# Prompt attention by pairs of heads: 64-row score products, sums in 64-column halves

## The chip, the cores and the metric

One core of a Trainium2 chip runs the kernel. A core has TensorE (PE, matrix products, with the loads of its stationary operand shown as PEld), VectorE (DVE), ScalarE (ACT), GpSimd (POOL) and SyncE (SP, which issues most of the transfers); each works through its own instructions in order, and they wait for one another through counting semaphores. The metric is the device time of one execution in microseconds (us): the median of the runs, lower is better.

## The reference

One inference step of a decoder layer for a prompt of 512 tokens and a sample group of 8 sequences x 8 tokens with 256 past tokens each, all in 32-bit floats. A combined projection of x feeds three mixers: a short gated convolution, dilated window attention (12 heads of 64 in three groups, the groups merged per head by their softmax denominators), and NSA attention (8 query heads, 2 key heads, three branches: compressed blocks, selected blocks, window, each a softmax of its own times a sigmoid gate). Their outputs are gated, mixed, normalised, and followed by a mixture of 16 experts. With these sizes a prompt head of the dilated kind is one softmax over the three groups' keys together; an NSA head is three. What the change touches is, for one head, one block of 128 queries and one list of keys:

```
s = (q @ k.T) * 64**-0.5 + bias[distance]      # masked keys: bias -1e30
p = exp(s - max(s)) ;  p = p / sum(p)          # NSA: one softmax for each branch, times its gate
y = p @ v
```

## The kernel before

The kernel writes each engine's instructions out by hand. PE first does the projections (to line 992), then prompt attention, sample attention, the gates and branches (line 883), and the experts (lines 1217, 1229). PSUM has 8 banks of 512 columns.

Prompt attention runs over 48 units (line 155), each one head and one block `qt` of 128 queries: 16 dilated ones and 32 NSA ones (4 heads `j` x 4 blocks x 2 key heads `g`). A turn below means the four blocks of one pair of dilated heads or of one `j`: eight units. A unit has three segments of keys (`segments`, line 176): dilated 128 x min(2, qt+1), 128 x (qt+1), 128 x (qt+1); NSA 31 compressed keys and twice 128 x (qt+1). For each unit:

- ACT puts the head's 64 query rows into a 128-row buffer `q_pad` whose other rows are zero (`put_queries`, line 1363), so that a score product can use all 128 rows of the keys, where two heads lie one above the other (`scores`, lines 1013 and 1018; banks 0 to 3 in turn).
- DVE adds the bias to each segment and takes its maximum (`biased_scores`, line 1661), then the joint maximum (dilated, line 1666) or a clamp of the three (NSA, line 1668).
- ACT takes exponentials with row sums (line 1408): one for the whole row (dilated) or three (NSA).
- DVE makes the factors (lines 1677 to 1682) and scales the probabilities (line 1685).
- PE transposes them by tiles of 128 keys, four tiles to a bank, banks 4 and 5 in turn (`turn`, line 1044), ACT copies each bank (line 1427), and PE multiplies with the values into 64 of 128 rows of bank 6 or 7 (`sums`, line 1085). DVE copies those out (lines 1694, 1697).

An fp32 product takes PE two passes (two MATMUL records), a transpose one. PE runs one loop over units u (from line 1129): scores(u), turn(u-2), sums(u-3). ACT goes take_turned(u-2), exponentials(u), put_queries(u+2); before take_turned(0) it builds the sample's queries (`build_queries`, line 1386), 20 small copies, which wait for two memsets on POOL (lines 2032, 2033). DVE goes biased_scores(u), take_sums(u-4), scale_probs(u-1).

Sample attention comes in two halves of four sequences. For each sequence 1792 columns of cached keys are loaded (`load_keys`, line 716, three buffers in turn) and turned by PE (`turn_keys`, line 1061) and copied by DVE (line 1738), four banks to a sequence; then scores (lines 1023, 1032), and sums with loaded values (lines 1100, 1114). SP issues the loads of sequences 0 and 1 before prompt attention, 2 and 3 when the last prompt scores are done, and 4 to 7 behind values.

Of the kernel before, what the change touches and what calls it, by code (L numbers as in the profile page):

```python
# [10 lines left out]
ALU = mybir.AluOpType  # L11
# [62 lines left out]
def shape_constants():  # L74
# [3 lines left out]
    unseen = np.where(end <= query, 0.0, NEG).astype(np.float32)  # L78
# [76 lines left out]
def attention_units():  # L155


    dil = [("dil", 2 * c + r, qt) for c in range(2) for qt in range(QT) for r in range(2)]
    nsa = [("nsa", (g, j), qt) for j in range(4) for qt in range(QT) for g in range(2)]
    return dil + nsa  # L160
# [11 lines left out]
UNITS = attention_units() + sample_units()  # L172
N_DIL, N_PROMPT = QT * 4, QT * 12
# [28 lines left out]

def begins_half(u):

    return u < len(UNITS) and UNITS[u][0] == "sdil"


def fill_plan():

    fills = []  # L210
    for u in range(len(UNITS) + 3):
# [3 lines left out]
        if begins_half(u):  # L215
            half = UNITS[u][1]
            fills += [("keys", 4 * half + n, f) for n in range(4) for f in range(4)]
# [5 lines left out]
FILLS = fill_plan()  # L223

# [29 lines left out]
def bass_hybrid_decoder_step_kernel(nc, A, C, O):  # L254
# [10 lines left out]
    f_owner, f_act, f_dve = owners([(k, (w, f)) for k, w, f in FILLS], lambda k, a: k == "probs")  # L265
# [14 lines left out]
    with ctx:  # L280
# [59 lines left out]
        q_pad = [view(41464 + 384 * r, 3, P) for r in range(2)]  # L340
# [4 lines left out]
        sum_rows = view(46296, 256)  # L345
# [59 lines left out]
        u_last = view(52720, 4, 18)  # L405
        stat = [[view(52792 + 16 * i + 4 * j, 3) for j in range(4)] for i in range(2)]
# [21 lines left out]
        x_in = sems("x_in", NT)  # L428
        const_in = sem("const_in")
# [19 lines left out]
        q_pad_zeroed = sem("q_pad_zeroed")  # L449
        q_put = sem("q_put")  # L450
# [16 lines left out]
        res_in, late_in, ple_in = sems("res_in", NT), sem("late_in"), sem("ple_in")  # L467
# [105 lines left out]
        def probs_of(u, s, a, w):  # L573

            o = first_column(UNITS[u], s) + a
            return (probs if u < N_PROMPT else sample_probs)[u % 3][:, o:o + w]
# [6 lines left out]
        def load_new_dil_values(eng, n):  # L583
            eng.dma_start(new_dil_v[n % 4][0:TNEW], vtok[n * TNEW:(n + 1) * TNEW, QT, 0:768]).then_inc(new_dil_v_in[max(0, n // 2 - 1)], 16)

# [49 lines left out]
        def _(sp):  # L635
# [101 lines left out]
            load_keys(0)  # L737
            load_keys(1)

            sp.wait_ge(score_read, 3 * N_DIL)  # L740
# [11 lines left out]
            load_nsa_values(0)  # L752

            sp.wait_ge(scored, 3 * N_PROMPT)
            sp.wait_ge(turned, fill_at["probs", N_PROMPT - 3, len(key_tiles(UNITS[N_PROMPT - 3])) // 4] + 1)
            load_keys(2)
            load_keys(3)
            sp.wait_ge(score_read, 3 * N_PROMPT)
# [5 lines left out]
            for n in range(4, 7):  # L764
                load_keys(n)
            sp.wait_ge(summed, N_PROMPT)
            load_nsa_values(4)
            load_keys(7)
            sp.wait_ge(summed, N_PROMPT + 1)
# [17 lines left out]
            sp.wait_ge(scored, 3 * (N_PROMPT + 4))  # L787
# [20 lines left out]
            for i in range(NT):  # L808
                sp.dma_start(res[0:token_rows(i), i, :], x_rows(i)).then_inc(res_in[i], 16)
# [68 lines left out]
        def _(pe):  # L878
# [116 lines left out]

            def scores(u):
# [7 lines left out]
                if u < N_PROMPT:  # L1004
                    pe.wait_ge(q_put, u + 1)
                for s, w in enumerate(widths):
# [4 lines left out]
                    if kind == "dil":  # L1011
                        end = (qt + 1) * P
                        mm = nc.tensor.matmul(dst[:, 0:w], q_pad[h % 2][:, s, :], kT[:, 2 * s + h // 2, end - w:end],  # L1013
                                              start=True, stop=True)
                    elif kind == "nsa":
                        g, j = h
                        keys = kcT[:, 0:w] if s == 0 else kT[:, 5 + s, 0:w]
                        mm = nc.tensor.matmul(dst[:, 0:w], q_pad[g][:, 0, :], keys, start=True, stop=True)  # L1018
                    elif kind == "sdil":
# [44 lines left out]
            def sums(u):  # L1064
# [8 lines left out]
                if kind in ("dil", "nsa"):  # L1073
                    r0 = h % 2 * DH if kind == "dil" else h[0] * DH
                    start = (qt + 1) * P - segments(UNITS[u])[0]
                    for x, (s, a, w) in enumerate(tiles):
                        if kind == "dil":
                            key = a + (start if s == 0 else 0)
                            vals = vtok[:, key // P, s * 256 + h * DH:s * 256 + h * DH + DH]
                        elif s == 0:  # L1080
                            vals = vcp[0:w, h[0] * DH:h[0] * DH + DH]
                        else:
                            c = (SEL_V, WIN_V)[s - 1] + h[0] * DH
                            vals = vtok[:, a // P, c:c + DH]
                        mm = nc.tensor.matmul(dst[r0:r0 + DH, 0:P], vals, pT_u[0:w, x, :],  # L1085
# [1095 lines left out]
```

## Time and profile before

| | us |
|---|---|
| median of 3 runs (lowest, highest) | 1548.4 (1546.01, 1549.52) |
| span of the profiled execution | 1542.6 |
| that execution's PE / DVE / ACT / POOL busy | 1457.6 / 391.8 / 236.8 / 105.1 |

The span runs from the first to the last instruction of one profiled execution; the runs' times hold some 6 us more around it. Busy time is the union of an engine's records; a PE record includes the emptying of the array, so that two products in line overlap in the records. "Granted clock" is the mean share of TensorE's full clock (2.4 GHz; the other level is 1.2 GHz) in a stretch.

### The profile page before, as it was taken

Reading aid. Unit: us, or ns where it says so; the run is one execution under the profiler, and the core shown is the slowest. Engines: PE = TensorE matmul, PEld = TensorE weight load, DVE = VectorE, ACT = ScalarE, POOL = GpSimd, SP = SyncE. Lnnn points to the kernel's source line nnn. Section 1 sums busy time; section 2 is a strip of 40 time slices with the busy share of each in tenths; the row PEclk is TensorE's granted clock in tenths of the full one; section 3 lists DMA queues with packets and bytes.
Section 4 is the critical chain, followed back from the end, with each engine's and each line's share of the span. In section 5 each row is a group of like instructions: output and inputs, shape, how many; then the busy total and the mean of one; then the engine's idle time right before and its main releaser. Section 6 shows DMA issues by size and latency. Waiting matters only on the chain.

```text
span 1542.6 us, 15347 instructions
## 1 busy us (share of the span) xinstructions
PE 1457.6 (94%) x5945; PEld 941.5 (61%) x5945; DVE 391.8 (25%) x1144; ACT 236.8 (15%) x641; POOL 105.1 (7%) x152
## 2 busy tenths in 40 slices
PE   7999999999799998799999999989989999999963
PEld 4777567777577775567777776464434444444421
DVE  1120012010566776401010100532221111111107
ACT  1001000000566663100000000010010000000001
POOL 1000000010300002100000000000200000000022
PEclk8999999999899999759999999979999999999987
DMA  9954133411301005646202002550079999999632
GB/s 269 105 102 118 64 125 109 111 36 68 127 4 52 1 1 152 214 137 183 110 0 82 0 1 100 201 194 1 15 274 331 349 336 326 331 346 336 214 106 106
DMA packets 121207, 221.19 MB, mean 143 GB/s; under 512 B 19088, under 2 KB 58832, under 8 KB 120981
## 3 DMA queue, kind: packets, MB, share of 16 engines
q1 hardware_dynamic: 106806, 181.78, 35.3%
q0 software_dynamic: 14336, 38.52, 9.8%
q8 instruction: 43, 0.70, 0.2%
q14 instruction: 22, 0.18, 0.0%
HBM read 194.40 MB, written 24.27 MB: 142 GB/s over the span
## 4 chain that ended last, share of the span: by engine, by line
PE 91%; DVE 3%; DMA 2%; issue 1%; ACT 1%; SPq 1%; POOL 0%; POOLq 0%; DVEq 0%
PE ps L883 33%; PE ps L1217 14%; PE ps L509 10%; PE ps L1229 7%; PE ps L1085 5%; PE ps L933 4%; PE ps L1018 3%; PE ps L971 2%; PE ps L1044 2%; PE ps L1114 2%; PE ps L1013 2%; PE ps L1180 1%; PE ps L1211 1%; PE ps L1100 1%; PE ps L1061 1%
## 5 line engine op out<-in xcount | busy, mean ns | idle before, releaser
L883 PE MATMUL ps<-arena 128*128 128x288 f32 x2080 | 510.4, 408 | 0.5 <-DVE arena L1705 0.5
L883 PEld LDWEIGHTS ps<-arena 128*128 128x128 f32 x2080 | 396.9, 191 | 110.5 <-DVE arena L1705 0.7
L1217 PE MATMUL ps<-arena 128*128 128x512 f32 x512 | 226.8, 596 | 1.9 <-DVE arena L1902 1.9
L1217 PEld LDWEIGHTS ps<-arena 128*128 128x128 f32 x512 | 96.7, 192 | 117.9 <-issue 117.9
L509 PE MATMUL ps<-arena 128*128 128x512 f32 (+3 forms) x456 | 151.8, 545 | 1.7 <-DVE arena L1862 1.7
L509 PEld LDWEIGHTS ps<-arena 128*128 128x128 f32 (+1 forms) x456 | 66.9, 173 | 83.0 <-issue 82.0
L1229 PE MATMUL ps<-arena 128*128 128x512 f32 x256 | 112.6, 593 | 0.9 <-DVE arena L1905 0.9
L1085 PE MATMUL ps<-arena 128*64 128x128 f32 (+1 forms) x600 | 80.9, 280 | 4.4 <-ACT arena L1427 4.4
L1229 PEld LDWEIGHTS ps<-arena 128*128 128x128 f32 x256 | 47.5, 190 | 55.2 <-issue 54.0
L1661 DVE CUSTOM_DVE_ANT_0 arena<-ps,arena 128x31 f32<-128x31 f32 (+4 forms) x162 | 63.3, 406 | 64.2 <-PE ps L1018 28.2
L1408 ACT ACTIVATE arena<-arena 128x31 f32<-128x31 f32 (+10 forms) x126 | 68.2, 542 | 42.8 <-DVE arena L1666 42.2
L1085 PEld LDWEIGHTS ps<-arena 128*64 128x64 f32 (+1 forms) x600 | 63.7, 137 | 17.6 <-issue 12.0
L1427 ACT COPY arena<-ps 31x128 f32<-31x128 f32 (+6 forms) x160 | 51.5, 379 | 85.0 <-PE ps L1044 84.7
L933 PE MATMUL ps<-arena 128*128 128x384 f32 (+1 forms) x192 | 63.9, 494 | 0.0
L1464 ACT ACTIVATE arena<-ps 128x576 f32<-128x576 f32 x24 | 15.6, 651 | 261.7 <-PE ps L883 261.7
L1044 PE MATMUL ps<-arena 128*128 128x128 f32 (+3 forms) x344 | 51.6, 284 | 4.3 <-ACT arena L1427 3.2
L1044 PEld LDWEIGHTS ps<-arena 128*128 128x128 f32 (+3 forms) x344 | 40.2, 140 | 23.6 <-issue 13.4
L933 PEld LDWEIGHTS ps<-arena 128*128 128x128 f32 x192 | 36.3, 190 | 26.6 <-issue 10.0
L1861 DVE TENSOR_TENSOR arena<-arena,ps 128x576 f32<-128x576 f32 x16 | 12.1, 754 | 152.3 <-PE ps L883 152.3
L1018 PE MATMUL ps<-arena 128*128 128x31 f32 (+4 forms) x192 | 50.2, 398 | 0.0
L1685 DVE TENSOR_SCALAR arena<-arena 128x31 f32<-128x31 f32 (+10 forms) x126 | 42.1, 384 | 1.9
L1931 DVE TENSOR_TENSOR arena<-arena,ps 128x512 f32<-128x512 f32 x16 | 11.0, 688 | 106.2 <-PE ps L1217 106.2
(227 smaller groups left out, 955.6 us busy)
## 6 DMA issues: line engine op xcount, KB each, us to landing
arena<-expert_w_gate_dram SPq DMA_DIRECT2D x16, 2048.0 KB, 9.4
arena<-expert_w_up_dram SPq DMA_DIRECT2D x16, 2048.0 KB, 8.7
arena<-expert_w_down_dram SPq DMA_DIRECT2D x16, 2048.0 KB, 9.8
arena<-w_in_dram SPq DMA_DIRECT2D x12, 1024.0 KB, 13.2
arena<-w_in_dram SPq DMA_DIRECT2D x7, 1536.0 KB, 7.9
y_d<-arena POOLq DMA_DIRECT2D x16, 512.0 KB, 8.4
arena<-w_in_dram SPq DMA_DIRECT2D x3, 2048.0 KB, 15.5
arena<-cache_dil_w_dram SPq DMA_DIRECT2D x22, 256.0 KB, 3.5
```

The source lines that it names most:

```text
L509: return lambda k: nc.tensor.matmul(product_rows(n, i, h)[:, 0:w], lhs(k)[:, i * P:i * P + m], rhs(k, h), start=(k == 0), stop=(k == chunk ...
L883: mm = nc.tensor.matmul(bank(n, b)[:, 0:HALF], lhs(k), rhs[:, k, b * HALF:(b + 1) * HALF], start=(k == 0), stop=(k == chunks - 1))
L933: mm = nc.tensor.matmul(bank(n, 0)[0:m, 0:w], xT[:, k, i * P:i * P + m], slot[:, k, :], start=(k == 0), stop=(k == KC - 1))
L1018: mm = nc.tensor.matmul(dst[:, 0:w], q_pad[g][:, 0, :], keys, start=True, stop=True)
L1044: mm = nc.tensor.transpose(turn_bank(n)[0:w, x * P:(x + 1) * P], probs_of(u, s, a, w), ident)
L1085: mm = nc.tensor.matmul(dst[r0:r0 + DH, 0:P], vals, pT_u[0:w, x, :], start=(x == first), stop=(x == final))
L1217: mm = nc.tensor.matmul(ps[:, 2 + j, :], xgT[s][:, k, :], w[:, k, :], start=(k == 0), stop=(k == KC - 1))
L1229: mm = nc.tensor.matmul(ps[:, 5 + h, :], hT[:, k, :], w[:, k, 512 * h:512 * h + 512], start=(k == 0), stop=(k == 3))
L1408: last = nc.scalar.activation(seg, seg, ACT.Exp, bias=neg_max[:, s:s + 1], accum_out=total[:, s:s + 1])
L1427: last = nc.scalar.copy(probsT[u % 2][0:w, 4 * f + x:4 * f + y, :], turn_bank(n)[0:w, x * P:y * P].rearrange("p (a q) -> p a q", q=P))
L1661: ins = v.tensor_tensor_reduce(probs_of(u, s, 0, w), ps[:, (3 * u + s) % 4, 0:w], table(u, s, w), 1.0, -3e38, ALU.add, ALU.max, top[:, s:s ...
L1685: last = v.tensor_scalar(seg, seg, scale[:, s:s + 1], None, ALU.mult)
```

## The change

Two heads of a pair (rows 0 to 63 and 64 to 127 of the same query and key tensors) are now worked on together, in 24 pairs (`PAIRS_P`) instead of 48 units. The scores are two products of 64 rows straight from `qT` and `kT`, so `q_pad` and its copies go. Transposes fill a bank with two tiles of both heads; the sums write one head to rows 0 to 63 and the other to rows 64 to 127 of a bank, and DVE copies both at once. The signs are turned (queries and biases negative, minimum for maximum, exponentials with scale -1), so that NSA needs no clamp; the gate goes into the scaling. Exponentials, scaling, transposes and sums signal for each segment or each bank. POOL builds the sample's queries instead of ACT. The probabilities' and the copied tiles' room (`pair_probs`, `ring`) now lies where cached keys 0, 1 and 2 go, so those loads move. In the diff, cut below, `pair_scores` to `pair_sums` and the first loop over v are PE's, the second loop over v is ACT's, and `pair_biased`, `pair_scale` and the loop over x are DVE's.

```diff
-        probs = [view(o, 1280) for o in (42232, 35832, 37112)]
+        pair_probs = [view(o, 2, 1280) for o in (46336, 35832, 38904)]
+        ring = [view(41464 + 512 * i, 4, P) for i in range(RING)]
...
         k_cache = [view(o, 1792) for o in (46592, 48384, 41464)]
...
+def pair_fills(v):
...
+    tiles = key_tiles(PAIRS_P[v])
+    if PAIRS_P[v][0] == "nsa":
+        return [tiles[:1]] + [tiles[x:x + 2] for x in range(1, len(tiles), 2)]
+    return [tiles[x:x + 2] for x in range(0, len(tiles), 2)]
...
-            load_keys(0)
-            load_keys(1)
...
-            sp.wait_ge(score_read, 3 * N_DIL)
+            sp.wait_ge(pair_read, 6 * N_DIL)
...
+            sp.wait_ge(turned, pair_turned(N_PAIRS - 3))
+            load_keys(0)
+            load_keys(1)
...
+            sp.wait_ge(pair_read, 6 * N_PAIRS)
             sp.wait_ge(keys_kept, 1)
             for n in range(1, 4):
                 load_nsa_values(n)
             for n in range(4):
                 load_new_nsa_values(n)
...
+            sp.wait_ge(pair_summed, len(PAIR_FILLS))
+            load_keys(2)
+            load_nsa_values(4)
+            for n in range(3, NSEQ):
                 load_keys(n)
...
+            def pair_scores(v, first, end):
...
+                for x in range(first, end):
+                    s, r = x // 2, x % 2
+                    n, w = 6 * v + x, widths[x // 2]
+                    if n >= 4:
+                        pe.wait_ge(pair_read, n - 3)
+                    rows = slice(r * DH, r * DH + DH)
...
+                    nc.tensor.matmul(ps[:, n % 4, 0:w], query, keys, start=True, stop=True).then_inc(pair_scored, 1)
+            def pair_turn(v, f):
+                n = fill_at["pair", v, f]
+                if n >= 2:
+                    wait_emptied(pe, f_owner, n - 2, act_turned, dve_turned)
...
+                for x, (s, a, w) in enumerate(part):
+                    pe.wait_ge(pair_scaled, pair_steps(v) + (2 if joint else 2 * s + 2))
+                    for r in range(2):
+                        mm = nc.tensor.transpose(turn_bank(n)[0:w, (2 * x + r) * P:(2 * x + r + 1) * P],
+                                                 pair_seg(v, r, s, a, w), ident)
+                mm.then_inc(turned, 1)
...
+            def pair_sums(v, f):
...
+                fill_emptied(pe, "pair", v, f)
...
+                        mm = nc.tensor.matmul(dst[r * DH:r * DH + DH, 0:P], vals, part[0:w, 2 * x + r, :],
...
+            pair_scores(0, 0, 4)
+            for v in range(N_PAIRS + 1):
+                if v < N_PAIRS:
+                    pair_scores(v, 4, 6)
+                if v + 1 < N_PAIRS:
+                    pair_scores(v + 1, 0, 4)
+                if v == N_PAIRS:
+                    turn_keys(0)
+                    turn_keys(1)
+                if v:
+                    fills = len(pair_fills(v - 1))
+                    for f in range(fills + 2):
+                        if f < fills:
+                            pair_turn(v - 1, f)
+                        if f >= 2:
+                            pair_sums(v - 1, f - 2)
+            turn_keys(2)
+            turn_keys(3)
...
+            for v in range(N_PAIRS + 1):
+                if v < N_PAIRS:
+                    pair_exponentials(v)
+                if v:
+                    take_pair(v - 1)
...
+            def pair_biased(v):
...
+                for s, w in enumerate(segments(PAIRS_P[v])):
+                    for r in range(2):
...
+                        dve.wait_ge(pair_scored, n + 1)
...
+                        nc.vector.tensor_tensor_reduce(v_out, ps[:, n % 4, 0:w], pair_table(v, r, s, w), 1.0, CLAMP,
+                                                       ALU.add, ALU.min, top[:, r, s:s + 1]).then_inc(pair_read, 1)
+                if PAIRS_P[v][0] == "dil":
+                    dve.wait_ge(pair_read, 6 * v + 6)
+                    nc.vector.tensor_reduce(least, top, AX_X, ALU.min).then_inc(pair_max, 1)
...
+            def pair_scale(v):
...
+                dve.wait_ge(pair_exp, pair_steps(v + 1))
...
+                link(nc.vector.tensor_scalar(total, total, TINY, None, ALU.max))
+                link(nc.vector.reciprocal(scale, total))
+                for s, w in enumerate(widths):
+                    for r in range(2):
...
+                        nc.vector.tensor_scalar(seg, seg, scale[:, r, s:s + 1], gate, ALU.mult, ALU.mult).then_inc(pair_scaled, 1)
...
+            for x in range(N_PAIRS + 1):
+                if x < N_PAIRS:
+                    pair_biased(x)
+                if x >= 2:
+                    take_pair_sums(x - 2)
+                if x == N_PAIRS:
+                    take_keys(0)
+                    take_keys(1)
+                if x:
+                    pair_scale(x - 1)
+            take_keys(2)
+            take_keys(3)
+            take_pair_sums(N_PAIRS - 1)
```

Not shown: the exponentials (dilated: one for each head over the whole row, after `pair_max`; NSA: one for each segment and head, after that segment's `pair_read`), POOL's 20 copies of queries ahead of its gate transfers, and the residual's load, which now counts on another semaphore.

## Rows read from the trace of the kernel before

**Rows 1.** The page's parts 1 and 4: busy time; shares of the chain.
```profile
PE 1457.6 (94%) x5945; PEld 941.5 (61%) x5945; DVE 391.8 (25%) x1144; ACT 236.8 (15%) x641; POOL 105.1 (7%) x152
...
PE 91%; DVE 3%; DMA 2%; issue 1%; ACT 1%; SPq 1%; POOL 0%; POOLq 0%; DVEq 0%
```

**Rows 2.** By stretch: length; busy PE, PEld, DVE, ACT, POOL; granted clock; DMA share; GB/s.
```profile
393.00:406.79 13.79, 7.04 (x31) 5.61 (x31) 6.07 (x32) 9.98 (x32) 4.33 (x7) 0.79 0.64 216
...
406.79:442.05 35.26, 34.78 (x211) 27.03 (x212) 19.50 (x77) 21.11 (x43) 3.64 (x7) 0.94 0.05 15
442.05:474.64 32.59, 32.11 (x212) 25.18 (x212) 20.92 (x89) 20.10 (x53) 0.00 (x0) 1.00 0.20 63
...
505.62:536.59 30.97, 30.41 (x193) 22.29 (x194) 22.67 (x113) 20.78 (x80) 0.00 (x0) 1.00 0.00 1
...
588.50:600.50 12.00, 8.65 (x57) 5.88 (x57) 9.44 (x16) 0.00 (x0) 0.94 (x2) 1.00 0.71 196
600.50:617.30 16.80, 16.51 (x196) 10.50 (x196) 7.39 (x38) 7.20 (x29) 3.24 (x11) 1.00 0.44 132
617.30:636.30 19.00, 10.72 (x64) 7.64 (x62) 9.82 (x16) 0.00 (x0) 5.76 (x10) 0.73 0.88 268
636.30:684.20 47.90, 47.00 (x281) 32.21 (x281) 11.03 (x54) 9.59 (x36) 0.00 (x0) 0.61 0.38 123
```

**Rows 3.** The chain that ended last, prompt attention: start us, us, what.
```profile
419.60 0.87 PE ps L1044 x8
...
512.01 1.37 PE ps L1085 x10
513.38 2.14 PE ps L1018 x6
...
528.87 2.25 PE ps L1085 x18
```

**Rows 4.** The chain again: sample scores in two 64-column halves, half 0.
```profile
602.96 1.16 PE ps L1032 x12
```

**Rows 5.** DVE's groups by shape, 395 to 588: busy us, mean ns of one.
```profile
L1661 DVE CUSTOM_DVE_ANT_0 arena<-ps,arena 128x512 f32<-128x512 f32 x24 | 16.6, 692 | 6.9 <-PE ps L1018 5.0 <-PE ps L1013 1.9
L1661 DVE CUSTOM_DVE_ANT_0 arena<-ps,arena 128x384 f32<-128x384 f32 x24 | 13.0, 556 | 2.9 <-PE ps L1013 1.2 <-PE ps L1018 0.8
...
L1685 DVE TENSOR_SCALAR arena<-arena 128x384 f32<-128x384 f32 x20 | 8.1, 439 | 0.1
L1697 DVE COPY arena<-ps 64x128 f32<-64x128 f32 x28 | 8.0, 285 | 0.4
L1685 DVE TENSOR_SCALAR arena<-arena 128x31 f32<-128x31 f32 x32 | 7.7, 241 | 1.1
...
L1680 DVE RECIPROCAL arena<-arena 128x3 f32<-128x3 f32 x32 | 5.6, 176 | 1.1
```

**Rows 6.** ACT's groups by shape, 395 to 588.
```profile
L1427 ACT COPY arena<-ps 128x512 f32<-128x512 f32 x27 | 14.9, 584 | 17.3 <-PE ps L1044 17.3
...
L1408 ACT ACTIVATE arena<-arena 128x1280 f32<-128x1280 f32 x4 | 5.5, 1370 | 0.1
```

**Rows 7.** Instructions in order of time, 384 to 410: start us, us, [idle before].
```profile
394.95 0.29 DVE L1661 CUSTOM_DVE_ANT_0 arena<-ps,arena 128x128 f32<-128x128 f32 x1 [2.01 <-ACT arena L1382]
...
399.73 1.38 POOL L2032 MEMSET arena<- 128x1536 f32 x1 [6.61 <-DMA kv_sample_out<-arena]
...
401.81 3.04 ACT L1394 COPY arena<-arena 64x64 f32<-64x64 f32 x12 [3.52 <-POOL arena L2033]
...
406.79 1.54 PE L1085 MATMUL ps<-arena 128*64 128x128 f32 x6 [4.39 <-ACT arena L1427]
```

**Rows 8.** SP's issues of one sequence's keys; below, a transfer's time, page part 6.
```profile
582.59 1.50 SPq L570 DMA_DIRECT2D arena<-cache_dil_w_dram  x3
...
585.36 1.48 SPq L714 DMA_DIRECT2D arena<-cache_nsa_kv_dram  x2
...
arena<-cache_dil_w_dram SPq DMA_DIRECT2D x22, 256.0 KB, 3.5
```

More of the change, by code:

```diff
@@ L77, in shape_constants @@
     end = np.arange(PROMPT_CMP)[None, :] * CMP_STRIDE + CMP_BLOCK - 1
-    unseen = np.where(end <= query, 0.0, NEG).astype(np.float32)
+    unseen = np.where(end <= query, 0.0, -NEG).astype(np.float32)
     ramp = np.zeros((P, 52), np.float32)
@@ L210, in fill_plan @@
     fills = []
+    for v in range(N_PAIRS):
+        if v == N_PAIRS - 1:
+            fills += [("keys", n, f) for n in range(2) for f in range(4)]
+        fills += [("pair", v, f) for f in range(len(pair_fills(v)))]
+    fills += [("keys", n, f) for n in range(2, 4) for f in range(4)]
     for u in range(len(UNITS) + 3):
@@ L214, in fill_plan @@
             fills += [("probs", u - 2, f) for f in range((tiles + 3) // 4)]
-        if begins_half(u):
-            half = UNITS[u][1]
-            fills += [("keys", 4 * half + n, f) for n in range(4) for f in range(4)]
+        if u and begins_half(u):
+            fills += [("keys", 4 * UNITS[u][1] + n, f) for n in range(4) for f in range(4)]
         if u >= 4 and UNITS[u - 4][0] == "sdil":
@@ L223 @@
 FILLS = fill_plan()
+RING = 4
+PAIR_FILLS = [x for x in FILLS if x[0] == "pair"]
 def later_tasks():
@@ L1010, in scores @@
                     dst = ps[:, seg % 4, :]
[L1011 to L1019, printed above, removed]
+                    if kind == "sdil":
                         o = 272 + 528 * (s - 1) if s else 0
@@ L1072, in sums @@
                 first, final = 0, len(tiles) - 1
[L1073 to L1085, printed above, removed]
-                                              start=(x == first), stop=(x == final))
-                elif kind == "sdil":
+                if kind == "sdil":
                     for i, count in ((0, 64),) if h == 0 else ((1, 32), (2, 32)):
@@ L1348, in _ @@
                     c = a + (6 if kind == "nsa_q" else 0)
-                    last = nc.scalar.mul(halves(qT[:, c]), pair(n)[:, :, 0:HALF], SCALE)
+                    last = nc.scalar.mul(halves(qT[:, c]), pair(n)[:, :, 0:HALF], -SCALE)
                 elif kind == "dil_k":
@@ new lines, in take_pair @@
+            def take_pair(v):
+                for f, part in enumerate(pair_fills(v)):
+                    n, x = fill_at["pair", v, f], ring_at["pair", v, f]
+                    act.wait_ge(turned, n + 1)
+                    if x >= RING:
+                        act.wait_ge(pair_summed, x - RING + 1)
+                    w, wide = part[0][2], 2 * len(part)
+                    nc.scalar.copy(ring[x % RING][0:w, 0:wide, :],
+                                   turn_bank(n)[0:w, 0:wide * P].rearrange("p (a q) -> p a q", q=P)).then_inc(act_turned, 1)
```

278 lines of the change are left out of this document (167 added, 111 removed).

## The prediction

> **What bounds the kernel now.** I read the page's engine shares and the shares of its chain first [rows 1]: TensorE (PE) is busy 94% of the 1542.6 us and 91% of the chain runs through it, so any time that TensorE gives up can count, unless what it then waits for lasts as long. The change touches only the attention, so I cut that part into stretches [rows 2]: from the end of the projections to the first prompt sums (393.0 to 406.8), two turns of the dilated heads (35.3 and 32.6), four turns of the NSA heads (31.0 each; one turn is eight units), then the sample: turning the cached keys of half 0 (12.0), half 0 (16.8), the keys of half 1 (19.0), half 1 (47.9). In an NSA turn PE is busy 30.4 of 31.0, VectorE (DVE) 22.7, ScalarE (ACT) 20.8. The others have room, but not much: with half of PE's work gone they are the longer ones.
>
> Then the chain inside an NSA turn [rows 3]. It stays on PE and gives prices. Sums of 10 passes take 1.37 and of 18 passes 2.25, so a pass of 128 columns is 0.11, and 0.27 is left over in each unit: three changes of the shape in use (to the 31-row tile, to the 128-row tiles, to the scores), 0.09 each. Eight transposes are 0.87, 0.11 each. The scores of a unit with two 512-column products are 2.14; without the two short passes of 0.11 that is 0.96 a product.
>
> **What PE saves.** An NSA turn has 48 value tiles, 96 passes, 10.5 us; its scores, 5368 columns in two passes each, are about as much (a pass of 128 is 0.11). Two heads side by side would halve both: 10.5 us a turn. A dilated turn saves 11.8 (108 passes of sums, as much of scores). If PE simply shrank, prompt attention would lose 42 + 24 = 66 us. For the column halves the trace has the case itself: twelve passes of sample scores in two 64-column halves take 1.16 us, of which eight have 264 columns and would take 0.22 each one after the other, 1.8 together [rows 4]. So column halves overlap. Row halves appear nowhere in this trace; their cost lies between nothing saved and half saved, and I take half, the value nearest to the column rows.
> The Trainium skill (TensorE: Matmul & The Clock Gate, Part 3) says of row tiles too that they run concurrently; no row here shows it, and the sum below would be the same by it.
>
> **What takes PE's place.** The old loop worked on unit u-2 and u-3 while scoring u, with 48 units; a wait for one engine was covered by another unit's work. The new PE order for pair v is: last two scores of v, first four of v+1, then transposes and sums of v-1, interleaved. I followed one step of the widest kind (scores 512 wide, the pair being turned 384 wide), each length a mean from a row [rows 5, 6]:
> - the last two scores side by side until DVE starts: 1.05
> - DVE adds the bias to both, 2 x 0.69 = 1.38. PE's scores of v+1 wait for these reads, so they hide here
> - DVE copies the older pair's sums out (0.29), then two small operations on the row sums (maximum with TINY, reciprocal), 0.18 each: 0.65
> - DVE scales the compressed segment for both heads and the next one, 2 x 0.24 + 2 x 0.44 = 1.36; only then do PE's long transposes have data
> - PE: 12 transposes x 0.11 = 1.32, 7 tile pairs of sums x 0.22 = 1.54, seven changes of shape x 0.09 = 0.63: 3.49. ACT's copies (0.58 for four tiles) hide beside them.
> Together 7.9 us. The other three steps of a turn come by the same addition, with 1.04 ns less per column (the slope of the two bias rows): 7.5 (128 wide, turning a 512 pair), 5.2, 6.2. A turn is 26.8 us instead of 31.0. So PE's 10.5 us are mostly paid back as waits: per pair, DVE's bias adds, statistics and scaling now stand in line with PE's work. What the change takes from DVE in a turn (16 of 24 small operations on row sums, all 8 clamps, 4 of 8 copies of sums: 24 x 0.18 + 4 x 0.29, some 5 us) is in this sum already, since the line counts only what remains. ACT's query copies go too; they were on no path except at the start.
>
> Dilated pairs have one maximum for three segments, so ACT's exponentials cannot start before the last score is read: in the widest step 1.05 + 1.38 + 0.25, then two exponentials of 1.37, 5.4 us in, and ACT's tile copies of v-1 are queued behind them [rows 6]. With two fills of transposes waiting for those copies the step is 9.3; the others come to 9.0, 5.2 and 7.3. A turn is 30.8, against 35.3 and 32.6.
> The Trainium skill (TensorEngine Tiling (Array Packing), section PSUM Bottleneck) says that tiling speeds up TensorE but not the emptying of PSUM. It speaks against the 66 us of a PE that simply shrinks, and the line above agrees with it: 3.4 of its 7.9 us are DVE's; the sum stays as it is.
>
> **The start.** Today ACT builds the sample's queries in front of its first tile copy: 20 copies, from 401.8 on, of which 12 alone take 3.0 us, after waiting 3.5 for POOL, whose memsets wait for a store to land. PE stands still for 4.4 us until ACT has copied [rows 7]. The change gives the copies to POOL, where they delay only the small gate transfers and the new keys, needed 150 us later: nothing, by that cover. DVE's first bias add stays at 394.95, since the gates come first [rows 7]; ten bias adds later (6 x 0.29 and 4 x 0.42) the second pair is read, so its step counts from about 397.8. Before, the same point was 406.8: 9.0 us.
>
> **The sample, where some is lost.** The first two key loads used to lie ready from 407 on. Their room now holds probabilities, so they start when pair 21 is turned, some 9 us before PE wants them. One sequence's keys take 4.25 us to issue (from 582.59 to the end of the issue that begins at 585.36) and some 3 more to land [rows 8]: in time for the first, 1 to 3 us late for the second, with value loads beside it; I take 2. Turning keys 0 and 1 costs 6 (half of the 12.0), and DVE takes them before it scales the last pair, whose scaling, transposes and sums (6.3) wait behind. Then the third load starts only when the last sum is done, because its room is the ring's: key 2 lands 7 us later, key 3 behind one value load at 14, both are turned by 17. On SP this wait stands in front of all later loads. Half 0 then costs 11.4 (16.8 less two prompt units' sums of 2.25 and eight transposes), the keys of half 1 13.4 instead of 19.0 (keys 4 to 6 have landed; key 7 waits for 4 to be turned).
> Sum: 397.8 + 2 x 30.8 + (4 x 26.8 - 7.5) = 559.1, where the last pair begins; + 6 + 6.3 + 2 = 573.4, end of the prompt; + 17 + 11.4 + 13.4 = 615.2, where half 1 begins. Before, it began at 636.3: 21.1 us gained. From this I take 4: PE now stands idle some 7 us for key 2, and the granted clock fell where keys were awaited and stayed down behind (1.00 in half 0, 0.73 in the keys of half 1, 0.61 in half 1 [rows 2]); half 0 at the lower level would cost 0 to 8 more. Half 1 and all behind it I leave as they are.
> The span becomes 1542.6 - 17.1 = 1525.5. The median of the runs is 5.8 above the profiled span; with that, 1531 us.
>
> **Rivals.**
> - Row halves do not overlap. Each step then waits up to 0.4 longer, less where DVE's add covers it: 0.3 x 23 = 7 us, 1539. For it: no row. Against it: the column rows.
> - The lower clock (slower). The new stage has PE waiting in every step, up to 1.5 us at a time, and streams a little over half the time, where before it was full. At the start, with PE busy 7.0 of 13.8 us, the clock had a mean of 0.79; while the keys of half 0 were turned, with PE busy 8.7 of 12.0, it stayed at 1.00 [rows 2]. A prompt stage wholly at 1.2 GHz would double 15.8 us of streaming a turn and 17.7 a dilated one; some 0.7 of that lies on the line, 66 us: 1597. It decides from about a quarter of the stage on; half gives 1564. For it: half 1, at a mean of 0.61 though PE was busy 47.0 of 47.9. Against it: the waits among those keys did no harm.
> - The gain goes in the sample: both halves at the low clock and key loads in the way of one another, 12 to 17 us more, 1545 to 1548. For it: 8 key sets and the values now share one stretch. Against it: DMA had share 0.44 to 0.88 there.
> - Engines overlap better than my line: dilated turns at 22 and NSA turns near 20.5, PE's halves saved in full, 42 us more, 1490. For it: DVE's 22.7 less 5 and ACT's 20.8 less its query copies are shorter than that. Against it: each wait named above is in the program order of one engine.
>
> **Chances.** Forecast 0.55 (1520 to 1542), row halves 0.10, low clock 0.17, lost in the sample 0.10, better overlap 0.08. A measurement can tell 0.2%, 3 us. Faster: 0.54 + 0.09 + 0.08 + 0.03 = 0.74; same 0.06; slower: the clock case and a little of the sample case, 0.20. The range 1508 to 1564 holds the forecast, the row and sample cases, the mild third of the clock case and the near part of the last, a little over 8 in 10.
>
> **What would show it.** Prompt sums beginning near 400 instead of 406.8; an NSA turn near 27 us with PE waiting for DVE's scaling; score passes of the two heads starting together (if not, the row rival); granted clock 1.00 between 410 and 560 (if not, the clock rival); PE idle for keys 2 and 3 after the last prompt sum. I am wrong if PE stays full in the prompt stage, or if the turns stay at 31.

## The result, and the profile after

The changed kernel takes 1552.7 us (median of 20 runs, 1548.7 to 1559.3) against 1547.4 for the kernel before in runs beside it: ratio 1.0035, 95% interval 1.0025 to 1.0046. It is slower by 0.35%, and the interval lies clear of no change. 1531 and faster was forecast; the sign was wrong, and the time lies inside the range of 1508 to 1564.

The profiled execution has a span of 1551.3 (before: 1542.6). The medians differ by 5.3: the execution profiled before was a faster one of its kernel. (Each run listed with its span takes 1.6 to 1.8 us longer than the span, not some 6; the rest of the 5.8 between median and span before was that execution.) 2.3 of the 8.7 us arose ahead of the change: DVE's first bias add of the attention starts at 397.24, before at 394.95 [rows 7]. In the other executions of the changed kernel and its variants it starts between 394.0 and 397.8, so it need not be the change's doing.

The page's parts 1 and 4, the lines that answer to [rows 1]:

```profile
PE 1431.0 (92%) x5945; PEld 911.7 (59%) x5945; DVE 362.6 (23%) x1004; ACT 216.7 (14%) x529; POOL 110.1 (7%) x171
...
PE 87%; DVE 6%; DMA 2%; SPq 2%; issue 2%; ACT 1%; POOL 0%; POOLq 0%; DVEq 0%; ACTq 0%
```

PE lost 27 us of work, and none of it came out at the end: PE's part of the chain fell from 91% to 87%, DVE's rose from 3% to 6%, SP's queue's from 1% to 2%.

By stretch (length; busy PE, PEld, DVE, ACT, POOL with counts; granted clock; DMA share; GB/s), as in [rows 2]. The cuts are the first scores of pairs 0, 4 (dilated), 8, 12, 16, 20 and 23 (NSA), then the first turned key, the last prompt sum, half 0, the keys of half 1, half 1 to the end of attention:

```profile
395.40:414.20 18.80, 15.21 (x102) 10.57 (x104) 12.16 (x54) 10.92 (x21) 9.87 (x28) 0.82 0.23 83
414.20:446.80 32.60, 26.48 (x212) 18.42 (x210) 16.12 (x68) 15.88 (x30) 3.57 (x6) 0.90 0.01 1
446.80:477.80 31.00, 24.86 (x206) 16.61 (x204) 15.86 (x75) 20.02 (x61) 0.00 (x0) 0.94 0.21 68
477.80:507.90 30.10, 25.32 (x194) 16.91 (x192) 17.39 (x84) 18.80 (x63) 0.00 (x0) 0.89 0.00 1
507.90:536.80 28.90, 24.01 (x194) 15.88 (x192) 17.39 (x84) 18.70 (x63) 0.00 (x0) 0.94 0.01 1
536.80:563.50 26.70, 22.62 (x152) 15.89 (x150) 12.64 (x63) 14.03 (x48) 0.00 (x0) 0.74 0.00 1
563.50:579.60 16.10, 12.36 (x86) 7.99 (x82) 8.59 (x34) 8.91 (x25) 7.32 (x18) 0.82 0.56 179
579.60:595.90 16.30, 12.43 (x84) 9.07 (x82) 7.79 (x17) 2.60 (x5) 0.00 (x0) 0.76 0.32 75
595.90:613.80 17.90, 6.15 (x34) 4.49 (x34) 5.20 (x9) 0.00 (x0) 2.00 (x3) 0.74 0.68 207
613.80:628.10 14.30, 12.95 (x151) 6.55 (x151) 6.27 (x33) 5.87 (x25) 1.34 (x8) 0.84 0.41 130
628.10:644.50 16.40, 10.00 (x60) 7.11 (x57) 9.63 (x16) 0.00 (x0) 5.76 (x10) 0.82 0.71 216
644.50:693.00 48.50, 47.74 (x282) 32.08 (x282) 10.49 (x51) 9.58 (x36) 0.00 (x0) 0.61 0.35 115
```

Three things are to be seen. The first three NSA turns take 31.0, 30.1 and 28.9, hardly less than the 31.0 of before, with PE busy for 24 to 25; of the fourth, three pairs alone take 26.7. The granted clock, 1.00 from the end of the first turn to half 0 in the kernel before, is below 1.00 in every stretch: part of each is spent at the lower of the two levels, 1.2 GHz. And 595.9 to 613.8 is new: PE works for 6.15 of 17.9 us.

The chain inside two steps of pairs 15 to 17 (start, us, what), as in [rows 3]:

```profile
507.03 1.11 PE ps L1043 x4
508.14 1.29 DVE arena L1747 x4
509.43 0.20 DVE arena L1777
...
510.18 0.31 DVE arena L1771
...
510.62 0.39 PE ps L1054 x2
...
511.41 1.11 PE ps L1054 x8
...
514.19 2.30 PE ps L1078 x24
516.49 0.47 PE ps L1043 x4
...
522.74 1.46 PE ps L1078 x24
524.20 0.68 PE ps L1043 x4
```

Further rows of the same chain. At 484.49 are the sums in another wide step; the others are the starts of steps:

```profile
465.18 0.68 PE ps L1043 x4
...
484.49 2.76 PE ps L1078 x24
...
529.53 0.90 PE ps L1043 x4
...
535.95 1.11 PE ps L1043 x4
...
557.49 0.68 PE ps L1043 x4
```

Both halves overlap: the two heads' 512-column scores take 1.11 together, and one alone was 0.96 in the working on [rows 3]; 24 passes of column-half sums take 1.46, where one after the other at 0.11 they would take 2.6. The step from 507.03 shows the forecast's line as it was written (scores, bias adds, copy of sums, statistics, scaling, then PE's long transposes). It also shows what the forecast left out: the same 24 passes take 2.76 at 484.49, 2.30 at 514.19 and 1.46 at 522.74. The granted clock had a mean of 0.50 in the first, 0.63 in the second (partly at the lower level) and 1.00 in the third, and no stretch of NSA pairs up to 579.6 is free of the lower level.

Turning keys 1, 2 and 3, PE's groups and the waits before them (start, us, group, count, then idle before and its releaser):

```profile
583.89 3.25 PE L1138 MATMUL ps<-arena 128*128 128x128 f32 x14 [1.43 <-DMA arena<-cache_nsa_kv_dram]
...
604.05 3.44 PE L1138 MATMUL ps<-arena 128*128 128x128 f32 x14 [8.13 <-DMA arena<-cache_nsa_kv_dram]
609.85 2.78 PE L1138 MATMUL ps<-arena 128*128 128x128 f32 x14 [2.36 <-DMA arena<-cache_nsa_kv_dram]
```

Keys 2 and 3, whose loads wait on SP for the last prompt sum, stop PE for 8.13 and 2.36 us, as the forecast had it; key 1 stops it for 1.43.

### The profile page after: what moved, and what is told of

It is laid out like the page before. It is cut to its first block, busy times and chain, and to the rows that moved or that the text cites. A ratio compares the mean times of both kernels' runs of the same rounds, so it can differ in the third digit from the quotient of the medians.

```text
span 1551.3 us, 15037 instructions
## 1 busy us (share of the span) xinstructions
PE 1431.0 (92%) x5945; PEld 911.7 (59%) x5945; DVE 362.6 (23%) x1004; ACT 216.7 (14%) x529; POOL 110.1 (7%) x171
## 4 chain that ended last, share of the span: by engine, by line
PE 87%; DVE 6%; DMA 2%; SPq 2%; issue 2%; ACT 1%; POOL 0%; POOLq 0%; DVEq 0%; ACTq 0%
PE ps L912 33%; PE ps L1299 14%; PE ps L526 10%; PE ps L1311 7%; PE ps L962 4%; PE ps L1054 3%; PE ps L1078 3%; PE ps L1000 2%; PE ps L1043 2%; PE ps L1177 2%; DVE arena L1747 1%; PE ps L1262 1%; DMA arena<-cache_nsa_kv_dram 1%; PE ps L1293 1%; PE ps L1163 1%
## 5 line engine op out<-in xcount | busy, mean ns | idle before, releaser
L526 PEld LDWEIGHTS ps<-arena 128*128 128x128 f32 (+1 forms) x456 | 67.1, 173 | 82.9 <-issue 81.9
L1054 PE MATMUL ps<-arena 128*128 128x128 f32 (+1 forms) x300 | 55.8, 320 | 23.2 <-DVE arena L1771 10.4
L1747 DVE CUSTOM_DVE_ANT_0 arena<-ps,arena 128x31 f32<-128x31 f32 (+4 forms) x144 | 51.7, 409 | 77.2 <-PE ps L1043 74.9
L1043 PE MATMUL ps<-arena 64*128 64x256 f32 (+4 forms) x288 | 54.7, 436 | 11.6 <-DVE arena L1747 9.4
L1054 PEld LDWEIGHTS ps<-arena 128*128 128x128 f32 (+1 forms) x300 | 36.7, 157 | 47.8 <-issue 36.1
L1078 PE MATMUL ps<-arena 128*64 128x128 f32 (+1 forms) x600 | 52.7, 322 | 2.2 <-ACT arena L1481 2.2
L1481 ACT COPY arena<-ps 128x512 f32<-128x512 f32 (+1 forms) x84 | 44.1, 537 | 59.0 <-PE ps L1054 58.8
L962 PEld LDWEIGHTS ps<-arena 128*128 128x128 f32 x192 | 36.4, 190 | 26.5 <-issue 10.0
L2002 DVE TENSOR_TENSOR arena<-arena,ps 128x576 f32<-128x576 f32 x16 | 12.1, 755 | 152.3 <-PE ps L912 152.3
L1043 PEld LDWEIGHTS ps<-arena 64*128 64x128 f32 x288 | 31.4, 200 | 26.3 <-DVE arena L1747 16.2
L1078 PEld LDWEIGHTS ps<-arena 128*64 128x64 f32 (+1 forms) x600 | 38.9, 160 | 13.4 <-issue 7.2
L1470 ACT ACTIVATE arena<-arena 128x31 f32<-128x31 f32 (+4 forms) x96 | 45.1, 473 | 10.8 <-DVE arena L1747 10.8
L1138 PE MATMUL ps<-arena 128*128 128x128 f32 x112 | 21.9, 348 | 17.6 <-DMA arena<-cache_nsa_kv_dram 15.7
## 6 DMA issues: line engine op xcount, KB each, us to landing
arena<-w_in_dram SPq DMA_DIRECT2D x3, 2048.0 KB, 14.8
```

What stands on the lines that cost most here:

```text
L526: return lambda k: nc.tensor.matmul(product_rows(n, i, h)[:, 0:w], lhs(k)[:, i * P:i * P + m], rhs(k, h), start=(k == 0), stop=(k == chunk ...
L962: mm = nc.tensor.matmul(bank(n, 0)[0:m, 0:w], xT[:, k, i * P:i * P + m], slot[:, k, :], start=(k == 0), stop=(k == KC - 1))
L1043: nc.tensor.matmul(ps[:, n % 4, 0:w], query, keys, start=True, stop=True).then_inc(pair_scored, 1)
L1054: mm = nc.tensor.transpose(turn_bank(n)[0:w, (2 * x + r) * P:(2 * x + r + 1) * P], pair_seg(v, r, s, a, w), ident)
L1078: mm = nc.tensor.matmul(dst[r * DH:r * DH + DH, 0:P], vals, part[0:w, 2 * x + r, :], start=(f == 0 and x == 0), stop=(f == len(fills) - 1 ...
L1470: nc.scalar.activation(seg, seg, ACT.Exp, bias=top[:, r, s:s + 1], scale=-1.0, accum_out=total[:, r, s:s + 1]).then_inc(pair_exp, 1)
```

## The experiments

Three theories of where the gain went. A: PE waits in every step, the clock falls for it, and the wide steps become 2 to 3 us longer. B: the moved key loads ate it. C: DVE's part of each step, at whatever clock. A rival to A is D: the clock falls because of the 64-row and 64-column forms themselves. Ratios are to the kernel before, with 95% intervals.

**Filling PE's waits.** The changed kernel with small extra products where PE waits:

```
+            def filler(v, count):
+                if v < N_PAIRS:
+                    for x in range(count):
+                        nc.tensor.matmul(ps[:, 6 + (v + 1) % 2, 256:256 + P], ident, ident, start=True, stop=True)
...
                     pair_scores(v, 4, 6)
+                    filler(v, 2)
...
                     pair_scores(v + 1, 0, 4)
+                    filler(v, 2)
...
+                        if f == 1:
+                            filler(v, 1)
```

> The changed kernel with five small extra products (the identity with itself, 128 columns each, into a part of PSUM that nobody reads) in each of the 24 prompt steps, placed where PE waits: two behind the last two scores of a pair, two behind the first four of the next, one before the second group of transposes. Theory A, the granted clock falls in the prompt because PE waits in every step: the clock is 0.97 or more from 440 to 560, the wide NSA steps fall from 9.5 to 10.7 to some 8, a turn from 30 to 33 to 27 to 28.5, and the time by 8 to 13 us, to 1540 to 1545. Rival D, the clock falls because of the 64-row and 64-column halves themselves, waits or not: the granted clock stays between 0.79 and 0.95, the fillers only stand in the way with 0.1 to 0.2 each, and the time rises by 5 to 15, to 1558 to 1568. Rival B, the gain went in the sample: the prompt's clock makes no more than 3 us either way, 1550 to 1556.

Measured: 1539.3, ratio 0.9946 (0.9925 to 0.9967). The same cuts, NSA pairs 12 to 15 (16 to 19 are the same to a hundredth) and 20 to 22, and the keys with the last pair:

```profile
473.50:500.90 27.40, 26.73 (x235) 19.02 (x234) 17.38 (x85) 18.61 (x62) 0.00 (x0) 1.00 0.01 1
...
528.30:549.00 20.70, 20.03 (x181) 14.55 (x180) 12.60 (x66) 13.87 (x47) 0.00 (x0) 1.00 0.01 2
...
561.90:583.80 21.90, 14.59 (x84) 10.73 (x82) 7.72 (x17) 2.70 (x5) 0.93 (x2) 0.61 0.33 95
```

and the whole NSA stretch up to the first turned key, here first in the changed kernel, then with the fillers:

```profile
446.80:579.60 132.80, 109.17 (x824) 73.29 (x820) 71.87 (x340) 80.46 (x256) 7.32 (x18) 0.88 0.12 38
```

```profile
443.60:561.90 118.30, 112.15 (x986) 80.14 (x985) 71.29 (x340) 79.71 (x256) 6.41 (x17) 1.00 0.11 36
```

With more work on PE the stretch is 14.5 us shorter, at a clock of 1.00 throughout. This is theory A, and with the time it gives. 5.6 are given back at once (21.9 for 16.3, the clock at 0.61): PE arrives at the keys earlier and waits longer for key 1, 5.10 for 1.43. (Between the two profiled executions, 13.9 apart, 3.3 lie ahead of the attention, which begins at 392.1 here and at 395.4 there; the stretches shown don't hold them.)

```profile
569.30 3.44 PE L1138 MATMUL ps<-arena 128*128 128x128 f32 x14 [5.10 <-DMA arena<-cache_nsa_kv_dram]
```

**DVE's order.** Statistics and scaling of the pair before, ahead of the last two bias adds:

```
                 if x < N_PAIRS:
-                    pair_biased(x)
+                    pair_biased(x, 0, 4)
+                    if x:
+                        pair_scale(x - 1)
+                    pair_biased(x, 4, 6)
                 if x >= 2:
                     take_pair_sums(x - 2)
...
-                if x:
-                    pair_scale(x - 1)
```

> The changed kernel with DVE's order turned: the statistics and the scaling of the pair before stand behind the first four bias adds of a pair, ahead of the last two, and the copy of sums last. In the changed kernel DVE was idle for some 4 us at that place (512.6 to 516.9) and scaled afterwards, while PE stood. Theory C, scaling, statistics and the copy of sums stood in PE's line (0.65 + 1.36 of the 7.9 in the widest step): an NSA step loses 1.0 to 2.0 at full clock, dilated ones about 1, PE waits less and the clock rises with it, so a turn goes from 30 to 33 to 23 to 25 and the time falls by 20 to 35 us, to 1518 to 1533. Rival, the next wait (ACT's tile copies behind the exponentials) is as late as the scaling: at most 8 us, 1545 to 1552.

Measured: 1532.1, ratio 0.9884 (0.9859 to 0.9909). The whole NSA stretch, and in it pairs 12 to 15 (16 to 19 take 23.9):

```profile
443.10:551.50 108.40, 95.64 (x825) 65.91 (x821) 71.97 (x337) 80.36 (x256) 6.35 (x17) 0.96 0.13 39
```

```profile
472.70:496.70 24.00, 21.81 (x198) 14.86 (x194) 17.80 (x84) 18.90 (x63) 0.00 (x0) 1.00 0.00 1
```

A turn falls to 24.0, and the stretch by 24.4. DVE's gap of 4.27 ahead of the next last bias adds, first row (changed kernel, DVE in order of time), is now used for statistics and scaling, second and third row (turned order, the same step), and the gap before the next bias add is 1.11:

```profile
516.94 0.29 DVE L1747 CUSTOM_DVE_ANT_0 arena<-ps,arena 128x128 f32<-128x128 f32 x1 [4.27 <-PE ps L1043]
```

```profile
499.14 0.17 DVE L1767 TENSOR_SCALAR arena<-arena 128x6 f32<-128x6 f32 x1
...
499.58 2.33 DVE L1773 TENSOR_SCALAR arena<-arena 128x31 f32<-128x31 f32 x6
...
503.01 0.29 DVE L1749 CUSTOM_DVE_ANT_0 arena<-ps,arena 128x128 f32<-128x128 f32 x1 [1.11 <-PE ps L1043]
```

No product was added here and the halves are all still there, yet the clock is 1.00 in these turns: theory D falls for these forms. The new order shortens the waits, and with them it also brings the clock back, so its 20.6 us are C and A together. The turn is 3.4 shorter than with the fillers at the same clock; but those carry 4.9 us more of PE's work a turn, 26.73 for 21.81, partly in waits, so the 3.4 is not DVE's alone. A run below has the fillers and the turned order together, with turns of 26.5 at 1.00: with the fillers in both and at the same clock, the order takes 0.9 off a turn. By these two C's own part lies between 0.9 and 3.4 a turn; no run shows it alone.

**The key loads left out, and moved.** First without the first four sequences' keys:

```
-            load_keys(0)
-            load_keys(1)
...
-            load_keys(2)
             load_nsa_values(4)
-            for n in range(3, NSEQ):
+            for n in range(4, NSEQ):
                 load_keys(n)
...
-                pe.wait_ge(k_in[n % 3], 96 * (n // 3 + 1))
-                keys = k_cache[n % 3]
+                if n >= 4:
+                    pe.wait_ge(k_in[n % 3], 96 * (1, 1, 1, 2)[n - 4])
+                keys = k_cache[n % 3 if n >= 4 else 0]
```

> The changed kernel without the loads of the first four sequences' keys; PE turns what lies in one of the key buffers instead, so the sample's scores of the first half are not the reference's, at the same work on PE, DVE and ACT. It prices the moved key loads with all that hangs on them. Theory B, the moved loads ate the forecast gain: the 10.5 us in which PE stood for keys 2 and 3, some 3 before the last pair, and the cold clock of half 0 (2.8) and the later keys (3) all go, 17 to 20 us, to 1533 to 1536, under the kernel before. Theory A, the prompt's clock is the larger part and the clock stays low at the end of the prompt anyway: only the bare wait goes, 9 to 12 us, to 1541 to 1544. Rival, value loads on the same queue keep the stage as long: under 4 us, 1549 or more.

Measured: 1536.9, ratio 0.9923 (0.9908 to 0.9937), 15.8 less than the changed kernel: between the two expectations, nearer to B. Then with all keys, in other rooms:

```
-        k_cache = [view(o, 1792) for o in (46592, 48384, 41464)]
+        k_cache = [view(o, 1792) for o in (30712, 46592, 48384, 35832, 46592, 48384, 41464, 46592)]
...
             load_dil_values(sp, 0)
-            load_dil_values(sp, 1)
-            load_nsa_values(0)
-            sp.wait_ge(turned, pair_turned(N_PAIRS - 3))
             load_keys(0)
+            sp.wait_ge(turned, pair_turned(N_PAIRS - 3))
             load_keys(1)
+            load_keys(2)
+            sp.wait_ge(turned, pair_turned(N_PAIRS - 2))
+            load_keys(3)
...
+            sp.wait_ge(turned, fill_at["keys", 0, 3] + 1)
+            load_dil_values(sp, 1)
-            for n in range(1, 4):
+            for n in range(4):
                 load_nsa_values(n)
```

> The changed kernel with its key loads moved and nothing else: sequence 0's keys go into the room of the dilated tables (free once the dilated pairs are read) and are loaded during the NSA pairs, keys 1, 2 and 3 into the rooms of pairs 21 and 22 as soon as these are turned, instead of into the ring after the last sum; two of the first value loads move behind them. Theory B (the loads' place costs what leaving them out saved, 15.8 us): 11 to 16 us less than the changed kernel, 1537 to 1542, the stage from the last prompt sum to half 0 falls from 17.8 to 6 to 8, half 0 runs at a granted clock near 1.00 in 12.2. Rival: issuing 27 loads one behind the other on SP (4.25 us for a sequence) keeps keys 2 and 3 late: 4 to 8 us, 1545 to 1549.

Measured: 1536.3, ratio 0.9934 (0.9909 to 0.9959). From the last prompt sum to half 0, half 0, and the keys of half 1:

```profile
593.40:599.70 6.30, 4.31 (x32) 2.95 (x35) 5.01 (x9) 0.00 (x0) 2.00 (x3) 1.00 0.46 149
599.70:611.80 12.10, 10.76 (x151) 5.65 (x151) 6.27 (x33) 5.88 (x25) 1.34 (x8) 1.00 0.51 153
611.80:631.50 19.70, 10.91 (x62) 7.92 (x59) 9.81 (x16) 0.00 (x0) 5.75 (x10) 0.74 0.85 242
```

The place of the loads cost 16.4 us, as much as leaving them out saved. In the profile 12.8 of it are seen: 11.6 between the last prompt sum and half 0 (6.3 for 17.9), 2.2 in half 0, which now has the clock at 1.00, 2.3 at keys 0 and 1; the keys of half 1 give 3.3 back. (The execution profiled took 1540.6, 4.3 above the median.) The prompt itself is as slow as in the changed kernel, with turns of 28.9 to 33.2.

**Both.** The turned order and the moved loads together.

> Both edits: DVE's turned order and the moved key loads. If the two costs lie in different stretches and add: 20.6 less by the order and 11 to 16 by the keys, 1516 to 1522. Rival with interaction: with the order turned the prompt ends 25 us earlier, so the values of half 0 and the keys of half 1 become the next wait: half of the keys' part is lost, 1523 to 1528. Other rival: no wait at the end of the prompt, so the clock, which fell to 0.63 there, stays up, and 3 to 5 more are gained: 1511 to 1516.

Measured: 1515.5, ratio 0.9796 (0.9776 to 0.9817). From the changed kernel's 1552.7 the order alone takes 20.6, the loads alone 16.4, both 37.2. They add: the two costs lie in different stretches and neither hides the other. This version beats both kernels.

**Is the clock still the limit?** Both edits with the fillers of the first experiment.

> Both edits and the five small extra products of the first experiment in each step. With the order turned PE already has the clock at 1.00 in most of the prompt, so the products help only in the dilated pairs and the first NSA turn (clock 0.82 to 0.94) and stand in the way elsewhere: between 3 less and 6 more than with both edits alone. If the clock were still what limits the prompt: 8 or more less.

Measured: 1524.6 (1513.4 to 1528.4), ratio 0.9858 (0.9836 to 0.9879): 9 more than without them, above what was expected. The profiled execution was the fastest of them, at 1513.4, and shows turns of 26.5 at a clock of 1.00, with PE busy almost throughout, where they were 24.0 without fillers (pairs 12 to 15):

```profile
474.20:500.70 26.50, 26.07 (x233) 18.97 (x232) 17.99 (x85) 18.60 (x62) 0.00 (x0) 1.00 0.00 1
```

Where the others lose 10 to 15 more is not shown. What it does tell: with the order turned, fillers no longer pay in the NSA turns.

**ACT's order in the dilated pairs.** Both edits, and the first two groups of copies ahead of the joint exponentials:

```
+                early = 2 if v and v < N_DIL else 0
+                if early:
+                    take_pair(v - 1, 0, early)
                 if v < N_PAIRS:
                     pair_exponentials(v)
                 if v:
-                    take_pair(v - 1)
+                    take_pair(v - 1, early, 9)
```

> Both edits, and for dilated pairs ACT copies the first two groups of transposes of the pair before ahead of the joint exponentials, not behind. PE waits 0.9 to 2.0 us there in six of eight dilated pairs. If that wait was the length of the step: 5 to 9 us less than with both edits alone, most of it in the dilated turns, their clock at 1.00. Rival: the exponentials end later by the copies, so DVE's scaling, which now stands ahead of the last bias adds, is late instead: within 2 us of both edits alone.

Measured: 1515.4, ratio 0.9786 (0.9766 to 0.9806): no change, as the rival had it. In this dilated step PE's longest wait is now for DVE (start, us, group, wait before it):

```profile
441.55 2.55 PE L1047 MATMUL ps<-arena 64*128 64x512 f32 x4 [1.82 <-DVE arena L1756]
```

**The queries on POOL alone,** in the kernel before:

```
             nc.gpsimd.tensor_copy(k_new, kT[:, :, SEQ:TOK]).then_inc(keys_kept, 1)
+            pool.wait_ge(queries_zeroed, 1)
+            pool.wait_ge(keys_kept, 1)
...
+                        link(nc.gpsimd.tensor_copy(dst, qT[rows, 2 * t + pr, SEQ:TOK].rearrange("p (n t) -> p n t", n=NSEQ)))
...
-                if u == 2:
-                    build_queries()
```

> The kernel before with one part of the change alone: the 20 query copies of the sample on POOL instead of ACT. The prediction's step: PE's 4.4 us of waiting for ACT's first tile copy goes, so 3.5 to 4.5 us less, 1543 to 1544. Rival: the cold clock of the first turn keeps its length in products, so that PE's fall in clock lasts until the same point and half of it is given back: 1 to 2 us, 1545.5 to 1546.5.

Measured: 1541.2, ratio 0.9946 (0.9933 to 0.9960), 7.2 less, more than either expectation. In its profile half 1 begins at 631.8 (before 636.3), though DVE's first bias add came 1.1 later: 5.6 gained. The wait of 4.39 [rows 7] is gone, and the clock is back sooner, at 1.00 in the first turn where it had 0.94 [rows 2]:

```profile
404.10:438.00 33.90, 33.42 (x218) 26.28 (x218) 20.56 (x84) 20.65 (x42) 10.29 (x26) 1.00 0.12 34
```

Of the 5.6, the wait is 4.4 and the faster first turn 1.4 (33.9 for 35.3); the rest of the 7.2 is not shown. So one part of the change is worth 0.5% by itself. If it is worth the same inside the change, the rest of the change costs that and 5.3 us more.

**The clock in half 1.** Both edits, with extra products where PE waits for the keys of half 1:

```
             def turn_keys(n):
+                for x in range({5: 5, 6: 24, 7: 2}.get(n, 0)):
+                    nc.tensor.matmul(ps[:, 7, 256:256 + P], ident, ident, start=True, stop=True)
```

> The kernel with both edits, and 31 small extra products (the identity with itself, 128 columns) where PE waits for the keys of half 1: 5 before sequence 5, 24 before sequence 6, where PE stood for 5.28 us, and 2 before 7. Theory: the granted clock falls there because PE waits, and half 1 then runs at the lower level (its mean was 0.63 over 48 us). With the wait filled the keys' stretch keeps the clock at 0.95 or more, and half 1 starts at 1.00; if it also stays there, its 48 us become 33 to 38 and the time falls by 10 to 15, to 1500 to 1505. Rival: half 1 lowers the clock by what it does itself, full or not: it starts at 1.00, is at the lower level again soon, and the time falls by 0 to 4, 1511 to 1516.

Measured: 1514.9, ratio 0.9786 (0.9767 to 0.9804), no different from both edits alone. The keys of half 1, the first 9.6 us of half 1, the next 10.0 and 17.0 more:

```profile
584.10:605.40 21.30, 16.59 (x118) 14.50 (x118) 9.88 (x16) 0.00 (x0) 5.63 (x10) 0.92 0.78 243
...
605.40:615.00 9.60, 9.57 (x105) 7.13 (x107) 3.28 (x16) 3.34 (x13) 0.00 (x0) 1.00 0.14 39
615.00:625.00 10.00, 9.80 (x51) 6.98 (x47) 4.55 (x25) 2.94 (x14) 0.00 (x0) 0.68 1.03 351
625.00:642.00 17.00, 17.00 (x101) 9.54 (x99) 1.03 (x4) 3.30 (x10) 0.00 (x0) 0.50 0.33 103
```

Half 1 starts at full clock and loses it with PE busy all the time. The rival holds: its low clock is not the doing of the waits for keys.

## Why the prediction was wrong

Half 1 was to begin at 615.2, with 4 us held back for a cold half 0; it began at 644.5, 29.3 later. By its own steps:

- **Overlap of the halves: right.** Row halves, which no row of before showed, overlap as the column halves do (1.11 for two where one is 0.96). The Trainium skill (TensorE: Matmul & The Clock Gate, Part 3) has row tiles run concurrently, and the trace agrees: four passes that would take 1.92 one after the other took the 1.11.
- **The start: right in kind.** The wait for the query copies went. The first sums came at 405.3, not near 400; the stage stood 3.1 behind the sum (the tenth bias add ended at 400.9, for 397.8). 2.3 of this lay ahead of the attention, and 0.6 is a slip in the sum: six bias adds of 0.29 and four of 0.42 after 394.95 end at 398.4.
- **Dilated turns: 2.7 late over the stage.** 30.8 was forecast; the turn from 414.2 took 32.6 at a clock of 0.90.
- **NSA steps: the step that failed, 14.8 late.** From the first step that turns an NSA pair (465.18) to the first turned key (579.65) it took 114.5 for 99.7. The line through DVE's bias adds, statistics and scaling was right, but it was priced at full clock in every step; the clock's share in the NSA turns was put at nothing. The narrow steps were as forecast (524.20 to 529.53 is 5.3 against 5.2; 529.53 to 535.95 is 6.4 against 6.2). The wide ones, 7.9 and 7.5, came to 7.7 to 10.8 (the two from 535.95 to 557.49 took 21.5 for 15.4). With the waits filled the clock was 1.00, the turn 27.4 against 26.8, and the stretch got back 14.5. Of the 3.4 us that are DVE's in the line of 7.9, only 1.7 (bias adds and copy of sums) empty PSUM; the other 1.7, statistics and scaling, are what the turned order moved.
- **The end of the prompt: nearly right.** Keys 0 and 1 with the last pair 2.0 late, keys 2 and 3 0.8 late (17.8 for 17). The moved loads cost 16 us against the other rooms, and the sum had carried most of that.
- **Half 0 and its followers.** Half 0 took 14.3 for 11.4, which the 4 held back cover; it takes 12.1 at full clock. The keys of half 1 were 3.0 late.

3.1 + 2.7 + 14.8 + 2.0 + 0.8 + 2.9 + 3.0 is 29.3.

The mechanism that failed stood among the rivals: the lower clock, at 66 us for a whole stage, deciding from about a quarter of it on. In the NSA stretch the mean is 0.88, and (1.00 - 0.88) / 0.5 is 0.24: a quarter of the time at the lower level. At that rival's own price, 0.7 of 15.8 us a turn, four NSA turns wholly at the lower level cost 44 and a quarter of that 11; 14.5 came back. So its price was of the right size, if low, and its chance of 0.17 too small. (For the whole stage the same price gives 69, not 66: the 1597 would be 1600 and the 1564 1566.) What spoke against it was one sentence, that waits among the keys of half 0 did no harm [rows 2]. Those were 12 us after a long full stretch; the new stage has waits in each of 24 steps. The same rows gave 0.79 for the start, so they pointed both ways: PE was busy 8.7 of 12.0 us among the keys at 1.00, 7.0 of 13.8 at the start at 0.79, and 109.2 of 132.8 in the new stretch at 0.88. With rows that disagree, the sum should have carried a part of the clock's price in each turn, as it did for half 0. That the time lies in the stated range is no hit of the forecast: it lies in the part that was there for this rival.

The rival in which the gain goes in the sample was met in part: of its 12 to 17 beyond the forecast, 8.7 were seen from the first turned key to half 1, 4 of them held back already.

## What to carry to other kernels

When a change gives an engine less work but makes it wait in every step, price those steps at the lower clock level too, and put a part of that price into the sum, instead of the clock of the full stretch that the change takes away. Look in the trace of the changed kernel for an engine that is idle just ahead of the work that the others wait for: here DVE scaled after a gap of 4 us, and scaling inside the gap was worth 20.6 us, with the clock that came back by it. Buffers that a change takes away from early loads can cost as much as the change was to gain (16 us here, of 17 forecast); look for another room before giving up the early start.

## What the runs showed of the hardware

- The clock falls inside a stage that looks busy: in pairs 20 to 22 PE was busy 22.6 of 26.7 us (536.8 to 563.5) at a mean of 0.74, and with fillers 20.0 of 20.7 at 1.00. At the lower level 24 passes of sums take 2.76, at the higher 1.46.
- Waits aren't the only thing that lowers it. In half 1, behind a stretch that the fillers kept at 0.92, PE was busy for 17.0 of 17.0 us at 0.50. The same 64 passes of sums take 4.33 in half 0 and 7.83 in half 1 (PE's groups of the kernel with both edits):

```profile
579.98 4.33 PE L1167 MATMUL ps<-arena 128*32 128x256 f32 x64
...
622.81 7.83 PE L1167 MATMUL ps<-arena 128*32 128x256 f32 x64
```

  A full DMA isn't needed for it. In the kernel before the clock also stands at 1.00 as half 1 begins and falls to 0.50 at 643.5; the DMA share is 0.30 in the 2.8 us ahead of that and 0.02 in the 2.7 behind, while half 0 kept 1.00 at a share of 0.44 [rows 2]. The fall comes within 28 passes of line 1114, of which the stretch of half 1 has four such groups and that of half 0 none:

```profile
640.67 5.60 PE L1114 MATMUL ps<-arena 15*128 15x64 f32 x28
...
640.67:643.50 2.83, 2.83 (x20) 2.49 (x20) 1.13 (x4) 2.17 (x11) 0.00 (x0) 1.00 0.30 88
643.50:646.20 2.70, 2.70 (x12) 2.23 (x11) 0.00 (x0) 0.00 (x0) 0.00 (x0) 0.50 0.02 5
```

  Whether these passes do it stays open: no run changes them.
